# Broadcasting the sample values over partitions with matmuls instead of through DRAM

### What does this kernel compute?

```python
def step(S, inp):        # per head: S is 64 x 64
    qi, bi, ki, vi = inp
    ...
    o = jnp.einsum('bhts,bhsv->bhtv', att, vi) + jnp.einsum('bhtc,bhcv->bhtv', qi * jnp.exp(bi), S)
    S = jnp.exp(bl)[:, :, 0, :, None] * S + jnp.einsum('bhsc,bhsv->bhcv', ki * jnp.exp(bl - bi), vi)
    return S, o
```

### What was edited?

The rows `v_s` no longer go through DRAM: the scratch tensor, its store, its two broadcast reads and their semaphores are gone. Instead TensorE, after unit 16 of each layer, multiplies `v_s` with a stationary operand that is one column of the identity broadcast to 64 columns, so that row b of `v_s` appears on 64 output partitions. Sixteen matmuls (8 samples x 2 head halves) of 128 columns fill two PSUM banks, which are two new turns in the order of the banks. VectorE multiplies each bank with the key gates into `kv_outer`, in two instructions instead of one.

```diff
@@ -75,6 +75,7 @@
     ["norm1"]
     + ["values T", "sample values T"]
     + [f"level {i} {h}" for i in range(9) for h in range(2)]
+    + ["sample values 0", "sample values 1"]
     + ["recurrence", "decayed keys T", "state"]
     + ["sample q T", "sample kv T 0", "sample kv T 1"]
     + ["scores 0 0", "scores 1 0", "scores 0 1", "scores 1 1", "scores 0 2", "scores 1 2"]
@@ -240,7 +241,6 @@
         kg_ready = sem("kg_ready")
         att_clear = sem("att_clear")
         v_tm_ready = sem("v_tm_ready")
-        v_out, v_rows_in = sem("v_out"), sem("v_rows_in")
         v_s_ready = sem("v_s_ready")
         level_ready = sem("level_ready")
         level_used = sem("level_used")
@@ -440,17 +440,6 @@
                             n = min(BAND, PAST // dil)
                             rows = io[f"cache{g}"][bass.ds(l, 1)].rearrange("l b (n d) c -> n (l b) d c", d=dil)
                             sp.dma_start(k_cache[0:n, :, g, :], rows[BAND - n:BAND, :, 0, 0:P]).then_inc(keys_in, 16)
-                    if p == 5:
-
-                        sp.wait_ge(v_s_ready, l + 1)
-                        sp.dma_start(io["v_scratch"], v_s[:, :, :].rearrange("b a c -> b (a c)")).then_inc(v_out, 16)
-                    if p == 6:
-
-                        sp.wait_ge(v_out, l * 16 + 16)
-                        vs = io["v_scratch"].rearrange("b (hp h v) -> h b hp v", hp=2, h=2)
-                        for h in range(2):
-                            sp.dma_start(kv_outer[h * HD:(h + 1) * HD, :, :, :],
-                                         vs[h].unsqueeze(0).to_broadcast([HD, SAMPLES, 2, HD])).then_inc(v_rows_in, 16)
                     if p == 9:
 
                         z_ready(sp, l, CT_V - 1)
@@ -671,6 +660,20 @@
                     transposes(l, "sample values T", [(hp * P, z[:, CT_CI + hp, PROMPT:TOK]) for hp in range(2)])
                 if 7 <= u < 16:
                     level(l, u - 7)
+                if u == 16:
+
+                    pe.wait_ge(v_s_ready, l + 1)
+                    for i4 in range(2):
+                        name = f"sample values {i4}"
+                        bank = use_bank(pe, l, name)
+                        for bb in range(4):
+                            for h in range(2):
+                                rows = slice(h * HD, (h + 1) * HD)
+                                b = i4 * 4 + bb
+                                mm = pe.matmul(bank[rows, bb * P:bb * P + P],
+                                               ident[0:SAMPLES, b:b + 1].to_broadcast([SAMPLES, HD]),
+                                               v_s[:, :, rows], start=True, stop=True)
+                        done(mm, name)
                 if u == 17:
 
                     pe.wait_ge(masked, l * 16 + 16)
@@ -1233,10 +1236,17 @@
                                                cos.unsqueeze(1).to_broadcast([P, 6, TOK]), ALU.mult))
                     if u == 17:
 
-                        dve.wait_ge(v_rows_in, (l * 2 + 2) * 16)
-                        ks = kg[:, :, PROMPT:TOK].rearrange("p h b -> p b h")
-                        dve.tensor_tensor(kv_outer, kv_outer, ks.unsqueeze(3).to_broadcast([P, SAMPLES, 2, HD]), ALU.mult)\
-                           .then_inc(outer_ready, 1)
+                        for i4 in range(2):
+                            bank = take(dve, l, f"sample values {i4}")
+                            b4 = slice(i4 * 4, i4 * 4 + 4)
+                            ks = kg[:, :, PROMPT + i4 * 4:PROMPT + i4 * 4 + 4].rearrange("p h b -> p b h")
+                            ins = dve.tensor_tensor(
+                                kv_outer[:, b4, :, :],
+                                bank[:, :].rearrange("p (b h v) -> p b h v", b=4, h=2),
+                                ks.unsqueeze(3).to_broadcast([P, 4, 2, HD]), ALU.mult)
+                            ins.then_inc(outer_ready, 1)
+                            dve.wait_ge(outer_ready, l * 2 + i4 + 1)
+                            dve.sem_inc(bank_taken[TURN[f"sample values {i4}"] % 4], 1)
                         dve.tensor_tensor(z[:, CT_Q:CT_V, :], z[:, CT_Q:CT_V, :], swapped_qk, ALU.add).then_inc(roped, 1)
                     if u == 18:
                         bank = take(dve, l, "recurrence")
@@ -1456,7 +1466,7 @@
                 pool.wait_ge(state_in, (l * 5 + 5) * 16)
                 fs = f_s[:, :, :].rearrange("p h b -> p b h").unsqueeze(3).to_broadcast([P, SAMPLES, 2, HD])
                 step(pool.tensor_tensor(state_s[:, :, :, :], state_s[:, :, :, :], fs, ALU.mult))
-                pool.wait_ge(outer_ready, l + 1)
+                pool.wait_ge(outer_ready, l * 2 + 2)
                 pool.tensor_tensor(state_s[:, :, :, :], state_s[:, :, :, :], kv_outer, ALU.add)\
                     .then_inc(state_s_ready, 1)
                 pool.wait_ge(roped, l + 1)
@@ -1607,7 +1617,6 @@
     io = {n: nc.dram_tensor(f"in_{n}", a.shape, mybir.dt.from_np(a.dtype), kind="ExternalInput").ap()
           for n, a in arrays.items()}
     io |= {n: nc.dram_tensor(f"out_{n}", s, F32, kind="ExternalOutput").ap() for n, s in outs.items()}
-    io["v_scratch"] = nc.dram_tensor("v_scratch", (SAMPLES, 2 * P), F32, kind="Internal").ap()
     io["q_scratch"] = nc.dram_tensor("q_scratch", (SAMPLES, NG * P), F32, kind="Internal").ap()
     trunk(nc, io)
     r = run_bass_kernel_spmd(nc, [{f"in_{n}": a for n, a in arrays.items()}], core_ids=[0]).results[0]
```

### What did one profiled run look like?

One profiled execution on the slowest core, in us unless ns is written; L12 is line 12 of the kernel. 1 busy time (PEld: TensorE's weight loads), 2 busy tenths in 40 slices (PEclk: granted clock), 3 DMA queues, 4 the chain that ended last, 5 costly groups with the idle time before them and its releaser, 6 DMA issues.

```text
span 836.4 us, 18035 instructions
## 1 busy us (share of the span) xinstructions
PE 810.4 (97%) x6988; PEld 796.4 (95%) x6988; DVE 574.1 (69%) x768; ACT 418.5 (50%) x590; POOL 273.9 (33%) x239
## 2 busy tenths in 40 slices
PE   3999999999999999999999999999999999999994
PEld 2999999999999999999999999999999999999994
DVE  7767797667877666544486688866777767645553
ACT  4623366755557666343353234774455666644430
POOL 6566286026720000111146824900565000001221
PEclk9999999999999999999999999999999999999998
DMA  9986879777567677776869676987675776787751
GB/s 289 290 259 215 307 215 291 236 236 274 202 209 255 223 238 263 254 239 240 275 179 305 205 266 235 274 286 248 227 248 177 252 251 216 260 274 241 243 197 53
DMA packets 173403, 201.69 MB, mean 241 GB/s; under 512 B 19744, under 2 KB 170608, under 8 KB 172016
## 3 DMA queue, kind: packets, MB, share of 16 engines
q1 hardware_dynamic: 172912, 199.44, 74.0%
q10 hardware_dynamic: 432, 1.43, 0.5%
HBM read 191.31 MB, written 51.90 MB: 291 GB/s over the span
## 4 chain that ended last, share of the span: by engine, by line
PE 96%; DVE 2%; DMA 0%; issue 0%; ACT 0%; SPq 0%; POOLq 0%; POOL 0%; DVEq 0%; ACTq 0%
PE main L578 29%; PE main L579 28%; PE main L580 28%; PE small L627 2%; PE small L594 1%; PE small L580 1%; PE small L579 1%; PE small L578 1%; DVE h_lo L1072 1%; PE small L638 1%; DVE w_lo L1065 1%; PE small L723 0%; DMA x<-in_xT 0%; PE small L778 0%; DVE x L1392 0%
## 5 line engine op out<-in xcount | busy, mean ns | idle before, releaser
L870 ACT ACTIVATE w_hi<-raw 128x1024 fp32r<-128x1024 f32 (+1 forms) x260 | 270.3, 1042 | 271.6 <-PE main L580 198.5
L578 PE MATMUL main<-h_hi,w_hi 128*128 128x264 f32 x1312 | 379.8, 289 | 14.6 <-DVE w_lo L1065 14.6
L1065 DVE TENSOR_TENSOR w_lo<-raw,w_hi 128x1024 fp32r<-128x1024 f32 (+1 forms) x260 | 345.0, 1329 | 66.0 <-ACT w_hi L870 61.0
L579 PE MATMUL main<-h_lo,w_hi 128*128 128x264 f32 x1312 | 372.5, 284 | 0.0
L580 PE MATMUL main<-h_hi,w_lo 128*128 128x264 f32 x1312 | 372.2, 284 | 0.0
L578 PEld LDWEIGHTS main<-h_hi,w_hi 128*128 128x128 f32 x1312 | 247.7, 189 | 19.6 <-DVE w_lo L1065 15.4
L579 PEld LDWEIGHTS main<-h_lo,w_hi 128*128 128x128 f32 x1312 | 248.1, 189 | 0.2
L580 PEld LDWEIGHTS main<-h_hi,w_lo 128*128 128x128 f32 x1312 | 246.7, 188 | 0.0
L578 PE MATMUL main<-a_hi,w_hi 128*128 128x264 f32 x512 | 145.2, 284 | 0.0
L579 PE MATMUL main<-a_lo,w_hi 128*128 128x264 f32 x512 | 145.0, 283 | 0.0
L580 PE MATMUL main<-a_hi,w_lo 128*128 128x264 f32 x512 | 145.0, 283 | 0.0
(11 more groups left out here) (185 smaller groups left out, 937.4 us busy)
## 6 DMA issues: line engine op xcount, KB each, us to landing
raw<-in_w_in SPq DMA_DIRECT2D x48, 1024.0 KB, 6.0
raw<-in_w_up SPq DMA_DIRECT2D x32, 1024.0 KB, 5.4
raw<-in_w_down SPq DMA_DIRECT2D x32, 1024.0 KB, 5.2
out_kvs<-in_cache SPq DMA_DIRECT2D x48, 512.0 KB
out_kvs<-in_cache SPq DMA_DIRECT2D x32, 496.0 KB
raw<-in_w_o SPq DMA_DIRECT2D x8, 1024.0 KB, 5.7
raw<-in_w_br SPq DMA_DIRECT2D x8, 768.0 KB, 4.9
gates<-q_scratch SPq DMA_DIRECT2D x4, 768.0 KB, 7.0
```

The lines of the kernel that those rows point to most:

```text
L578: pe.matmul(out[:, 0:TOK], wh, rh, start=start and k == 0, stop=False)
L579: pe.matmul(out[:, 0:TOK], wh, rl, start=False, stop=False)
L870: act.activation(w_hi[:, u % 4, 0:k, :], raw_of(u, k), ACT.Copy).then_inc(w_hi_ready, 1)
L1065: dve.tensor_tensor(w_lo[:, u % 4, 0:k, :], raw_of(u, k), w_hi[:, u % 4, 0:k, :].bitcast(F32), ALU.subtract).then_inc(w_lo_ready, 1)
```

### How long did it take before?

| | |
|---|---|
| median of 3 runs | 839.87 us (838.14 to 840.46) |
| profiled execution | 838.14 us, span 836.4 us |
| TensorE (PE) busy | 810.4 us, 97% |
| VectorE (DVE) busy | 574.1 us, 69% |
| ScalarE (ACT) busy | 418.5 us, 50% |
| GpSimd (POOL) busy | 273.9 us, 33% |
| chain that ended last | PE 96%, DVE 2% |
| granted TensorE clock | 0.996 of full |

### What was expected?

The prediction took TensorE, busy 97% of the span, to bound the kernel. Nothing back from the transfers and about 2.1 us of matmuls in each of two layers, +4.2 us, gave 844.0 us, between 842.0 and 845.8 us.

### What happened to the run time?

New time over old: 1.0053, so slower.

The changed kernel takes 843.99 us (median of 6 runs, 842.38 to 844.54), the kernel before 839.16 us beside it (median of 6, 838.14 to 840.46): a ratio of 1.0053, with a 95% interval of 1.0041 to 1.0066. That is 4.8 us more. The profiled execution took 843.98 us, with a span of 842.2 us against 836.4 us.

A forecast was written before the change was run, and what follows sets the result against it.

The forecast's parts named there:

- The removed transfers give nothing: DRAM scratch round trip per layer, 6 to 8 us from issue to landing, ended no TensorE wait; removal gives nothing back.
- The matmuls cost 2.1 us per layer, sized by the attend step: TensorE after unit 16: 32 added records cost about 2.1 us per layer, from attend's 36 in 2.3 us; +4.2 us together.
- No new wait comes on top: At the new step: two banks free at 75.9 us, TensorE arriving about 77.9 us; VectorE under 1 us more.
- The strongest way to an unchanged time: In the added matmuls, halves writing different output rows overlap: 1.1 us per layer, 842.1 us; within 0.3% had chance 0.16.
- The time, 844.0 us: Whole kernel: forecast 844.0 us, slower by 0.5%; slower by over 0.3% had chance 0.80.

### Why was the prediction right, and what it left out?

The main cause: TensorE bounds the kernel and did not wait where the change acts, so the time of the added matmuls goes onto the end in full. With the matmuls added and the DRAM round trip left in place the kernel took 844.48 us against 840.42 us; with both left out it took 840.66 us. In the profile of the changed kernel every main matmul behind the first group of added matmuls starts 2.1 us later than before, and behind the second 4.2 us, up to a fall of the clock that is told below.

- **The removed transfers give nothing.** Right. The store and the two broadcast reads ended no wait of TensorE: its main matmuls waited 14.6 us before and 14.3 us after, 13.3 us of both at the start of the program. The prediction took these for all of its waits and overlooked two of small matmuls, 2.1 us for GpSimd near the end and 0.9 us at 20 us; neither lies near the change, so nothing hung on it. Leaving the transfers out without putting the matmuls in, with the multiply still split, changed the time by a factor of 1.0001 (0.9985 to 1.0017), and in that profile moved the main matmuls nowhere but in a fall of the clock (1.6 us) and by a start of the program 0.5 us later.
- **The matmuls cost 2.1 us per layer, sized by the attend step.** Right. The timeline shows 2.1 us in each layer. The forecast came from 36 records of the attend step, of the same 128 columns and 64 output rows, that took 2.3 us; that the new ones have 8 input rows instead of 128 changed nothing that can be seen. With every matmul issued twice, each of 32 further records cost 0.056 us. The Trainium skill, page TensorE: Matmul & The Clock Gate, section Back-to-back issue gap, gives columns / 2.4 + 2.5 ns as the isolated gap from one matmul to the next at full clock, which makes 55.8 ns at 128 columns. Here the figure comes out of two float32 records that run at a time, a pair every 0.109 us; where float32 records fill all output rows, one of 264 columns takes 0.222 us, twice what the rule gives (112.5 ns), and the measurement decides.
- **No new wait comes on top.** Right. The two PSUM banks were free: VectorE was done with what they held, level 7, at 75.9 us, and the step started at 78.0 us. VectorE needed 0.5 us more from the multiply to the rotary sum, where the prediction allowed up to 1 us: 0.3 us of signalling was counted for each multiply and 0.15 us is seen. The sum ended at 86.9 us, 5 us ahead of its use.
- **The strongest way to an unchanged time, that the two halves of a pair run side by side at half the price, 1.1 us per layer.** The halves do run side by side, but the price isn't halved, as the 2.1 us held that already. The added records start in pairs, 0.007 us between the two and 0.109 us from pair to pair, and so do those of the attend step, from which the 2.1 us were taken. By the four records of the head norm, which fill all output rows (0.22 us for 264 columns, 0.108 us per 128), 32 records one after another would have come to about 3.5 us per layer, an estimate from these rows. The prediction counted the halves as something that might still come off its price; its sum was right because the group that it took the price from runs in halves too, which the prediction doesn't say, and that is luck in part. The same page of the Trainium skill, section Part 3: Packing small matmuls — row/col tiling, says that small matmuls placed on different tiles of the array run concurrently; the trace agrees, with the 0.007 us between the starts of a pair.
- **The time, 844.0 us.** Measured 843.99 us, but not by these steps alone. The sum started from the 839.87 us of three runs; six runs of the same kernel have a median of 839.16 us, so the starting point was 0.7 us high. The measured difference, 4.8 us, is 0.6 us over the 4.2 us of the sum. The two cancel, and that the forecast met the time to a hundredth of a us is luck. The term left out is TensorE's clock: in some executions it falls to half for a while (520.6 to 524.0 us in the profile of the changed kernel), which cost 1.5 us there, and it does so with and without the change. The profile before has no such fall, and there the granted clock is 0.996; 18 of 22 later runs of the same kernel have 0.994 or less. The six runs of each kernel lie in two groups of times; the lower groups are 4.1 us apart and the upper ones 4.2 us, as the sum has it.
- **The size of the clock's part.** Twice the matmuls cost 13.0 us rather than the 7.7 us that their records give. In the profile of that kernel TensorE fell to 1.2 GHz behind or within the longer step (granted clock 0.50 from 84 to 86 us and from 494 to 498 us), which cost 1.5 and 3.3 us, and twice more behind the sample recurrence, 1.6 and 1.4 us. In the profile of the changed kernel no fall followed the step; the one at 520 to 524 us came after the sample recurrence, which was there before.

### What carries over to other kernels?

Where the engine that sets the end did not wait, moving work onto it cost that work's whole time, however cheap it looks beside a DRAM round trip: here 16 small float32 matmuls per layer cost 4.2 us and the transfers they replaced cost nothing. Price such an insertion by the nearest group of like instructions in the trace, from the last main matmul before it to the first after it, with entry and exit. Like means like in its output rows too: here records that write alternating halves cost half of those that fill all rows. Then hold the same matmuls of the two profiles against each other, one by one: a part that costs shows as a step in their distance, and a part that costs nothing leaves it as it is. When the difference is near half a per cent, look at the granted clock and the span of each execution before explaining the last microsecond.

### What did the runs show of the hardware that was not expected?

- A busy TensorE lost its clock. In the stretches before and in the falls, TensorE counts as busy 2.00 of 2.00 us, and the granted clock still went from 1.00 to 0.50. In the changed kernel this came 0.5 us after the sample recurrence and a group of transposes (the rows below, then main matmuls that take 0.42 us instead of 0.28); in the kernels that leave the added matmuls out or keep the round trip beside them it came behind the same recurrence and transposes, in the first layer. With the new matmuls issued twice, it came there in both layers, and besides right after the 64 records in one layer and within them in the other. What of these steps brings it about was not separated, nor why other executions pass the same place at full clock.

```profile
517.72 2.03 PE L726 MATMUL small<-z,state_s 64*64 64x1 f32 x64
519.68 0.65 PE L583 MATMUL small<-consts,z 128*128 128x128 f32 x4
...
520.54 0.30 PE L567 MATMUL main<-h_hi,w_hi 128*128 128x264 f32 x1
520.86 0.42 PE L569 MATMUL main<-h_hi,w_lo 128*128 128x264 f32 x1
```

- Float32 matmuls into different output rows run side by side. A record that fills all 128 output rows costs 0.108 us per 128 columns (head norm); with two halves the records start 0.007 us apart in pairs, a pair every 0.109 us, and in the sample attend step, whose outputs lie in four quarters, four together every 0.11 us. Two matmuls in a row into the same half do not keep the other half from working: the state step, which issues so, starts its records in pairs too, 0.014 us apart.
- With 64 columns instead of 128, the step fell from 2.1 to 1.27 us per layer, 0.026 us per record. A floor of 0.041 us per record, as worked out from the 16 records of the state step, is not there. With 8 input rows in the half-width step and with 128 in the state step, a pair of 64-column records comes every 0.058 to 0.059 us, 0.029 us per record.
- Between 1.7 and 3.0 us of an execution lie outside the span. In 13 of 22 runs of the kernel before it was more than 2 us, and in none of 23 runs of the changed one; this alone moves a difference of medians by some tenths of a microsecond (0.7 us in time and 0.9 us in span between the kernel before and the one with half the columns). Its cause is open.
